# The first expert pair's rows formed turned, straight from the marks

## The diff under test

The two operands of the product change places: 128 columns of the normalised rows `h2` (every eighth feature) are now stationary, and the marks of the two experts move. The result is the turned form, in eight blocks of 128 columns in the same two banks. It is copied from there straight to `xgT`. The copies to `xr[0]` and the eight transposes go, and all three tiles' places follow the rows without a break. As `xr[0]` is no longer written here, GpSimd sets it to zero ahead of the gathers.

```diff
             def first_rows(l, j):
                 pe.wait_ge(pair0_marked.sem, pair0_marked.at(l, j + 1))
-                for n in range(2):
-                    mm = pe.matmul(ps[:, FIRST_BANK[n], :], first_marks(j)[:, 0:2, :].rearrange("p e s -> p (e s)"),
-                                   h2[:, j, 512 * n:512 * n + 512], start=(j == 0), stop=(j == TILES - 1))
-                    if j == TILES - 1:
+                for ch in range(CH):
+                    n, k = ch // 4, ch % 4
+                    mm = pe.matmul(ps[:, FIRST_BANK[n], k * P:(k + 1) * P], h2[:, j, ch::CH],
+                                   first_marks(j)[:, 0:2, :].rearrange("p e s -> p (e s)"),
+                                   start=(j == 0 and k == 0), stop=(j == TILES - 1 and k == 3))
+                    if j == TILES - 1 and k == 3:
                         mm.then_inc(first_ready.sem, 1)
...
-            def first_rows_T(l):
-
-                pe.wait_ge(first_copied.sem, first_copied.at(l, 2))
-                for b in range(2):
-                    turn_half(xr[0], b, ROWS_BANK + b).then_inc(xt_ready.sem, 1)
...
                 first_rows(l, 2)
-                first_places(l, (0, 1))
-                first_rows_T(l)
-                first_places(l, (2,))
+                first_places(l, range(TILES))
                 totals(l)
                 experts(l)
...
             def copy_rows_T(l, i):
-                act.wait_ge(xt_ready.sem, xt_ready.at(l, 2 * i + 1))
-                act.activation(xgT[:, 0:4, :].rearrange("p a b -> p (a b)"), ps[:, TURN_BANKS[0] if i else ROWS_BANK, :], ACT.Copy)\
+                if i:
+                    act.wait_ge(xt_ready.sem, xt_ready.at(l, 2 * i - 1))
+                else:
+                    act.wait_ge(first_ready.sem, first_ready.at(l, 1))
+                act.activation(xgT[:, 0:4, :].rearrange("p a b -> p (a b)"), ps[:, TURN_BANKS[0] if i else FIRST_BANK[0], :], ACT.Copy)\
                     .then_inc(xt_act.sem, 1)
...
-                act.wait_ge(first_ready.sem, first_ready.at(l, 1))
-                act.activation(xr[0][:, 0:512], ps[:, FIRST_BANK[0], :], ACT.Copy).then_inc(first_copied.sem, 1)
                 copy_rows_T(l, 0)
...
-                dve.wait_ge(first_ready.sem, first_ready.at(l, 2))
-                dve.tensor_copy(xr[0][:, 512:D], ps[:, FIRST_BANK[1], :]).then_inc(first_copied.sem, 1)
                 copy_rows_T(l, 0)
...
                 wait_alone(pool, logits_ready, logits_ready.at(l, TILES))
+                wait_alone(pool, results_out, results_out.at(l, results_out.step))
+                pool.memset(xr[0], 0.0)
                 pool.memset(xr[1], 0.0).then_inc(xr_zeroed.sem, 1)
```

More of the change, by code:

```diff
@@ L718, in build @@
         first_ready = signal("first_ready", 2)
-        first_copied = signal("first_copied", 2)
-        xt_ready = signal("xt_ready", 2 * PAIRS)
+        xt_ready = signal("xt_ready", 2 * (PAIRS - 1))
         xt_act, xt_dve = signal("xt_act", PAIRS), signal("xt_dve", PAIRS)
@@ L2419, in copy_rows_T @@
             def copy_rows_T(l, i):
-                dve.wait_ge(xt_ready.sem, xt_ready.at(l, 2 * i + 2))
-                dve.tensor_copy(xgT[:, 4:8, :].rearrange("p a b -> p (a b)"), ps[:, TURN_BANKS[1] if i else ROWS_BANK + 1, :])\
+                if i:
+                    dve.wait_ge(xt_ready.sem, xt_ready.at(l, 2 * i))
+                else:
+                    dve.wait_ge(first_ready.sem, first_ready.at(l, 2))
+                dve.tensor_copy(xgT[:, 4:8, :].rearrange("p a b -> p (a b)"), ps[:, TURN_BANKS[1] if i else FIRST_BANK[1], :])\
                     .then_inc(xt_dve.sem, 1)
@@ L2734, in fetch @@
                 if i >= 3:
-                    wait_alone(pool, xt_ready, xt_ready.at(l, 2 * (i - 2) + 2))
+                    wait_alone(pool, xt_ready, xt_ready.at(l, 2 * (i - 2)))
                 pool.indirect_dma_start(xr[i % 2], None, h2d, bass.IndirectOffsetOnAxis(ap=idxu[:, 2 * i + 1:2 * i + 2], axis=0),
```

## The computation

```python
g_sel = jnp.argmax(g_logits, axis=-1)
e_in = jnp.take_along_axis(e_logits, g_sel[:, None, None], axis=1)[:, 0]
top_v, top_i = lax.top_k(e_in, TOP_K_IN_GROUP)
...
a = jnp.einsum('nd,edf->nef', ht, w_gate)
u = jnp.einsum('nd,edf->nef', ht, w_up)
y = jnp.einsum('nef,efd->nd', jax.nn.silu(a) * u * gates[:, :, None], w_down)
```

## The kernel as it stood

| what | value |
|---|---|
| median of 3 runs | 1089.81 us (1088.01 to 1091.3) |
| profiled execution, its own time | 1089.13 us |
| its span | 1087.3 us |
| TensorE matmul busy | 1038.8 us (96%) |
| VectorE / ScalarE / GpSimd busy | 418.3 / 233.1 / 184.4 us |
| granted TensorE clock, 310 to 315 us and 315 to 320 us | 0.84 and 0.82 of full |
| the same, 830 to 835 us and 835 to 840 us | 0.72 and 0.60 |
| granted TensorE clock, 320 to 350 us and 840 to 970 us | 1.00 |

### Profiler output for the unedited kernel

One profiled execution on the slowest core, in us unless ns is written; L12 is line 12 of the kernel. 1 busy time (PEld: TensorE's weight loads), 2 busy tenths in 40 slices (PEclk: granted clock), 3 DMA queues, 4 the chain that ended last, 5 costly groups with the idle time before them and its releaser, 6 DMA issues.

```text
span 1087.3 us, 16556 instructions
## 1 busy us (share of the span) xinstructions
PE 1038.8 (96%) x6604; PEld 688.9 (63%) x6605; DVE 418.3 (38%) x1010; ACT 233.1 (21%) x562; POOL 184.4 (17%) x190
## 2 busy tenths in 40 slices
PE   8999999999999999989989999999999999998885
PEld 2766877547866665546548577774787666655542
DVE  0033446225875221121164344542586622112117
ACT  0322325120021111111233233432001211111123
POOL 0123402005011111111111200200501121111112
PEclk9999999999999999999999999999998999999998
DMA  8995942698989999999979922226897999999993
GB/s 353 285 289 112 335 165 93 250 377 292 387 351 387 418 419 418 418 417 417 403 271 278 321 79 78 92 89 232 285 423 307 366 419 420 418 417 420 418 381 161
DMA packets 101682, 338.63 MB, mean 311 GB/s; under 512 B 20220, under 2 KB 61260, under 8 KB 69476
## 3 DMA queue, kind: packets, MB, share of 16 engines
q1 hardware_dynamic: 87456, 309.31, 73.8%
q0 software_dynamic: 13280, 25.08, 7.2%
q10 hardware_dynamic: 868, 3.15, 0.7%
HBM read 333.60 MB, written 28.25 MB: 333 GB/s over the span
## 4 chain that ended last, share of the span: by engine, by line
PE 77%; DMA 13%; SPq 5%; DVE 2%; ACT 1%; issue 1%; DVEq 0%; ACTq 0%
PE ps L1119 18%; PE ps L1446 14%; PE ps L1112 9%; PE ps L1469 7%; SPq L959 5%; PE ps L1308 5%; PE ps L1050 4%; DMA ring<-in_exp_w_down 3%; PE ps L1300 3%; DMA ring<-in_exp_w_up 3%; DMA bias<-in_exp_w_down 3%; DMA arena<-in_exp_w_up 3%; PE ps L1415 2%; DMA ring<-in_w_mod 2%; PE ps L1407 2%; PE ps L1380 1%
## 5 line engine op out<-in xcount | busy, mean ns | idle before, releaser
L1119 PE MATMUL ps<-ring,arena 128*128 128x256 f32 x864 | 195.7, 383 | 1.2 <-ACT arena L1788 1.2
L1446 PE MATMUL ps<-ring,arena 128*64 128x256 f32 x1264 | 180.5, 381 | 4.5 <-DMA ring<-in_exp_w_up 3.0
L1119 PEld LDWEIGHTS ps<-ring,arena 128*128 128x128 f32 x864 | 162.7, 192 | 25.6 <-issue 4.8
L1446 PEld LDWEIGHTS ps<-ring,arena 128*64 128x64 f32 x1264 | 111.5, 137 | 50.7 <-issue 7.0
L1112 PE MATMUL ps<-arena,ring 128*128 128x384 f32 x288 | 96.9, 490 | 0.2 <-ACT arena L1793 0.2
L1446 PE MATMUL ps<-arena 128*64 128x256 f32 x528 | 90.9, 381 | 0.1
L1469 PE MATMUL ps<-ring,arena 128*64 128x512 f32 x304 | 83.3, 620 | 6.4 <-DMA ring<-in_exp_w_down 4.9
L2736 POOL DMA_INDIRECT arena<-token_rows,arena x30 | 30.9, 1029 | 289.8 <-PE ps L1415 215.4
L2430 DVE TENSOR_TENSOR arena<-arena,ps 128x256 f32<-128x256 f32 x32 | 13.5, 421 | 172.9 <-ACT arena L1863 172.9
L1112 PEld LDWEIGHTS ps<-arena,ring 128*128 128x128 f32 x288 | 53.3, 190 | 36.0 <-issue 1.8
L2421 DVE COPY arena<-ps 128x512 f32<-128x512 f32 x32 | 22.1, 692 | 121.5 <-PE ps L1415 121.5
(11 more groups left out here) (326 smaller groups left out, 1464.9 us busy)
## 6 DMA issues: line engine op xcount, KB each, us to landing
ring<-in_w_mod SPq DMA_DIRECT2D x46, 1024.0 KB, 7.7
ring<-in_exp_w_gate SPq DMA_DIRECT2D x44, 1024.0 KB, 24.1
ring<-in_exp_w_down SPq DMA_DIRECT2D x39, 1024.0 KB, 24.9
ring<-in_exp_w_up SPq DMA_DIRECT2D x37, 1024.0 KB, 23.1
ring<-in_w_in SPq DMA_DIRECT2D x24, 1024.0 KB, 12.3
arena<-in_exp_w_up SPq DMA_DIRECT2D x19, 1024.0 KB, 23.6
arena<-in_exp_w_gate SPq DMA_DIRECT2D x14, 1024.0 KB, 22.0
arena<-in_exp_w_down SPq DMA_DIRECT2D x13, 1024.0 KB, 28.6
```

What stands on the lines that cost most here:

```text
L1119: mm = pe.matmul(out[:, 0:w], hT[:, ch, where * P:(where + 1) * P], unit(l, name)[:, ch, 0:w], start=(ch == 0), stop=(ch == CH - 1))
L1446: mm = pe.matmul(ps[64 * w:64 * w + 64, i % 2, kind * FF:(kind + 1) * FF], xgT[:, ch, w * SLOTS:(w + 1) * SLOTS], weights[:, ch * FF:(ch + ...
```

## Forecast, written ahead of the run

The prediction took the expert stage as bound by weight loads waiting for freed buffers. A DMA gap 0.5 to 1 us smaller per layer gave 1 to 2 us in all, hence 1088.3 us, range 1085.0 to 1091.0.

## On the chip

Run time went up by 0.59%.

The changed kernel takes 1094.43 us (median; 1092.68 to 1098.02) against 1089.74 us for the kernel before, taken beside it. The ratio is 1.0059, with a 95% interval of 1.0046 to 1.0072: slower by 0.59%, about 6.4 us (the two medians alone lie 4.7 us apart). The forecast was 1088.3 us, a little faster.

The account below looks back on a forecast made before the run.

Parts of the forecast that it names:

- The price of a tile in the new form: First pair's rows: a tile with eight weight loads takes 2.0 to 2.2 us, 0.1 to 0.4 us more.
- reach the experts some 0.5 us earlier: Opening of the expert stage: TensorE gains 1.16 us and loses about 0.6, so it arrives some 0.5 us earlier.
- The second tile: Second tile of the first pair's rows: runs at about half speed (3.49 us) and may cost 0.6 us.
- What the eight turns and the copies that were taken out give back: Per layer, after the rows: turns save 1.16 us on the chain; VectorE's residual pass ends about 1 us earlier.
- The stage is bound by weights, and what counts is when buffers are released: Expert stage: issue of loads waiting for freed buffers counts more than TensorE's start; DMA gap shrinks 0.5 to 1 us per layer.
- a way to lose, to 1094 us: Strided weights at the lower clock: 6 us per tile instead of 3.5, experts 2 us later per layer; loss chance 0.12.
- The net of 1 to 2 us gained: Whole kernel, both layers weight bound afterwards: 1 to 2 us faster in all, 0.15%.

## Afterwards

### Why the prediction was wrong

The main cause of the loss is the load of the stationary operand (the operand that a PEld record loads). Every eighth column of the normalised rows is read, and a load of 128 columns took 335 ns instead of 192. Each of the three tiles took 3.9 to 4.0 us; before, the first and third took about 2 us, and the second, at the lower clock, 3.5 us. With neighbouring columns in place of every eighth, and everything else of the change as it is, a tile took 2.0 us at full clock, and the kernel 1085.39 us against 1087.86 us for the kernel before (ratio 0.9978, 0.9964 to 0.9991), where the change as made has 1.0059.

- *The price of a tile in the new form, forecast at 2.0 to 2.2 us: wrong, and this step failed.* It was read from the router's products, 16 records with 128 stationary columns in 1.85 us. Those columns lie side by side; the new product's do not. Strided columns were thought of, but only at the lower clock; at full clock the step was put at nothing without a reason. It cost about 2 us a tile there. For neighbouring columns the estimate holds (2.03 and 2.05 us). So TensorE did not reach the experts some 0.5 us earlier: from the first tile's rows to the first pair's gate product it was 20.0 us instead of 16.5.
- *The second tile, forecast to cost 0.6 us more because it runs at about half speed: near in size, by luck.* It took 3.98 us instead of 3.49 in the first layer and 3.99 instead of 3.57 in the second. With neighbouring columns it took 3.27 and 2.99 us, less than before, so in that run the new form alone cost nothing more there. The forecast's 0.6 us in all also left out the third tile, for which its own price asks 0.1 to 0.4 us more.
- *What the eight turns and the copies that were taken out give back: right in size.* From the end of the rows to the first pair's gate product it was 3.4 us before (319.92 to 323.36) and 2.4 us after (323.21 to 325.59); forecast was 1.16 us. From the loads that the rows release to those that VectorE's residual pass releases it was 9.5 us before (320.02 to 329.51) and 8.2 us after (323.31 to 331.50); forecast was about 1 us.
- *The stage is bound by weights, and what counts is when buffers are released: right, and it turned against the change.* The first rows release two buffers for weights. Counted from the first tile of rows, that came 4.5 us later in the first layer (17.8 against 13.2 us) and 3.4 us later in the second. The stream ran dry there: 41 GB/s near 323 us, where it had been above 400. Four products that nobody reads, put into the kernel before ahead of the third tile, cost 0.62% (0.42 to 0.83) without any strided load in the product. The same four products put behind the rows, ahead of the experts, left both releases where they were and cost 0.12% (-0.06 to 0.30). So most of the price is not TensorE's time, but the lateness of what waits for the rows.
- *The prediction named a way to lose, to 1094 us, with a chance of 0.12 for a loss above 0.3%: near the time, but wrong in its condition.* It put the price on strided weights at the lower clock, 6 us for a tile. The strided loads took 3.9 us in every tile, at a granted clock of 1.00 (305.5 to 309.5 us) as well as where it fell to 0.50 (317 to 318 us). The lower clock was not needed, and no tile took 6 us.
- *The net of 1 to 2 us gained:* with neighbouring columns in place of every eighth the kernel gained 2.4 us (0.22%, interval 0.09 to 0.36), somewhat more. The step took 0.81%.

Two things are not separated. After the change, the first pair's gate product ran partly at the lower clock and took 5.3 us in both layers instead of 3.6; no run isolates that. Since a delay of the whole gate product by 3.6 us cost 0.12%, with 0.30% at the top of its interval, these 1.7 us can't be the main part. With the delay ahead of the third tile, the gate product of the second layer ran at full clock (3.60 us), and in the 40 us from its first tile of rows the stream still moved 0.9 MB less than before (363 against 386 GB/s). And the hole behind the first rows and the one ahead of the loads released by the residual pass moved together in all runs, so their shares are open. The loads behind the rows came 4.5 and 3.4 us later in the two layers of the changed kernel and 2.5 and 2.3 us later with the delay ahead of the third tile, at about the same cost. Those behind the residual pass came 3.2 and 2.1 us later, and 2.5 and 2.3 us; they fit the cost better, which is no proof.

### What to carry to other kernels

Before two operands of a product change places, look at how the new stationary operand lies in memory: in this float32 product a step of 4 or 8 elements cost 330 ns a load where neighbouring columns or a step of 2 cost under 200. Take the price of a new instruction from a row with the same access pattern and of the same kind of operation, not only the same shape. The same pattern alone would not have helped here: the turns that the change removed also load every eighth column of a row, and eight of them took 1.16 us, so 16 such records would have been put at 2.3 us. And where a stage is bound by its weights, follow each instruction to the buffers that it releases: 3.5 us of TensorE cost 0.62% ahead of a release and 0.12% behind it.

### What the runs showed of the hardware

In a float32 product the price of a step is not gradual. At neighbouring columns a load of 128 float32 columns took 192 ns, at a step of 2 elements 196 ns, at 4 329 ns and at 8 336 ns. At a step of 8 it was the same at both clock levels, while a load of neighbouring columns went from 192 ns to as much as 338 ns when the granted clock fell to 0.50. The Trainium skill, Advanced Engine Details and Errata, section SBUF Cachelines, has lines of 16 bytes and says that at least two hits on a line are needed to absorb the access latency. By that rule a step of 2 float32 elements is free and steps of 4 and 8 pay alike, and in the product the trace agrees (196 ns, then 329 and 336 ns).

In a turn the same step costs far less. The kernel before turns the gathered rows at a step of 8 and the normalised rows block by block. The loads of the first kind took 193 ns, of the second 141 ns (durations in ns: least, median, most), both over the whole kernel:

```profile
L1415 PEld LDWEIGHTS ps<-kc,arena x256: 184/193/208, 320.7 to 1042.1; 128*128 128x128 f32 x128
```

```profile
L1326 PEld LDWEIGHTS ps<-kc,arena x48: 138/141/144, 286.3 to 829.4; 128*128 128x128 f32 x48
```

The matmul of a turn takes 276 and 273 ns. Why a product pays 143 ns for the step and a turn 52 ns, no run shows.

A faster opening moved the chain of work. With neighbouring columns the chain that ended last no longer runs through the first pair's products in the first layer: it goes from the places of the rows to the gather of the second pair's rows, 8.04 us long, for which TensorE waits 0.57 us. Before, TensorE waited 0.39 us there and the products were the chain.
